# Feed-forward down projection as seven block products for four chunks

## The diff under test

Four chunks (a quad) are taken together. The hidden activations of a quad and its rows of the down weight are seen as 2x2 blocks (two halves of tokens by two pairs of chunks; two pairs of chunks by two halves of columns), and the block product is made with seven block products instead of eight, by Strassen's scheme in Winograd's form. Each of the seven has two tiles of 128x512 with two chunks, so 12 matmuls. There are five quads in each feed-forward; the last two chunks go the old way. VectorE makes four sums of hidden blocks a quad and splits seven operands; GpSimd makes four differences of weight blocks, of 128x1024 each. The seven products are added over the quads into seven accumulators, three of which are places in `x` and four in `partial`; these are mixed once at the end of each feed-forward by GpSimd (4 adds of 128x1024) and VectorE (4 adds). The down weights are loaded 1 MB at a time into `wd`, the gate and up units into four `raw` slots (three before), and the ring has five slots up to the output projection. The transposed memory rows are made once, stored in DRAM, and read back twice. The diff, cut to its core:

```diff
--- before.py
+++ after.py
@@ -59,8 +59,13 @@
 C_G = C_F + FOX_HEADS
 
 
+QUADS = 5
+LOOP = 15
+FFN_UNITS = 8 + LOOP * (QUADS - 1) + 13
+PRODUCTS = 7
...
-        h_hi = place("h_hi", [P, 2, SEQ], F32R, z_r)
-        h_lo = place("h_lo", [P, 2, SEQ], F32R, z_r + 4096)
+        op_hi = place("op_hi", [P, PRODUCTS, 2, SEQ // 2], F32R, z_r)
+        op_lo = place("op_lo", [P, PRODUCTS, 2, SEQ // 2], F32R, z_r + 14336)
+        s_12 = place("s_12", [P, 2, 2, SEQ // 2], F32, z_r + 28672)
...
+        def down_part(q):
+
+            c0, c1 = slice(0, HALF), slice(HALF, D)
+            return (wd[0][:, :, c0], wd[1][:, :, c0], wd[1][:, :, c1], t_1[:, :, :], t_2[:, :, :], wd[0][:, :, c1],
+                    wd[1][:, :, c0])[q]
+
+        def hidden_part(q):
+
+            a, b = slice(0, SEQ // 2), slice(SEQ // 2, SEQ)
+            return (hf[:, 0:2, a], hf[:, 2:4, a], s_34[:, 1, :, :], s_12[:, 0, :, :], s_12[:, 1, :, :], s_34[:, 0, :, :],
+                    hf[:, 2:4, b])[q]
...
+                    if m == 3:
+                        if f == 0:
+                            sp.wait_ge(xt_full, T_X1)
+                        else:
+                            sp.wait_ge(s_full, HEADS + MEM_HEADS)
+                        for h in range(2):
+                            sp.dma_start(wd[h][:, :, :], d[:, 2 * h:2 * h + 2, :]).then_inc(wd_in[h], 16)
+                with sp.Fori(0, QUADS - 1) as i:
+                    gate_up(first + LOOP_GATES[2], 6, i)
+                    gate_up(first + LOOP_GATES[3], 7, i)
+                    gate_up(first + LOOP + LOOP_GATES[0], 8, i)
+                    for h in range(2):
+                        sp.wait_ge(unit_lo, upto(product_unit(f, 0, 5 + h) + 1, i, LOOP))
+                        sp.dma_start(wd[h][:, :, :], d[:, bass.ds(i * 4 + (4 + 2 * h), 2), :]).then_inc(wd_in[h], 16)
+                    gate_up(first + LOOP + LOOP_GATES[1], 9, i)
...
+            def differences(f):
+
+                with pool.Fori(0, QUADS) as i:
+                    made = 4 * QUADS * f
+                    b11, b21, b22, b12 = down_part(0), down_part(1), down_part(2), down_part(5)
+                    pool.wait_ge(wd_in[0], upto(16 * QUADS * f + 16, i, 16))
+                    nc.gpsimd.tensor_tensor(t_1[:, :, :], b12, b11, ALU.subtract).then_inc(t_made, 1)
+                    pool.wait_ge(wd_in[1], upto(16 * QUADS * f + 16, i, 16))
+                    pool.wait_ge(t_made, upto(made + 1, i, 4))
+                    nc.gpsimd.tensor_tensor(t_2[:, :, :], b22, t_1[:, :, :], ALU.subtract).then_inc(t_made, 1)
+                    nc.gpsimd.tensor_tensor(b12, b22, b12, ALU.subtract).then_inc(t_made, 1)
+                    pool.wait_ge(unit_lo, upto(product_unit(f, 0, 1) + 1, i, LOOP))
+                    pool.wait_ge(t_made, upto(made + 2, i, 4))
+                    nc.gpsimd.tensor_tensor(b21, b21, t_2[:, :, :], ALU.subtract).then_inc(t_made, 1)
+
+            def mix_products(f):
+
+                e, last = partial[f], sums_base(f) + 14 * (QUADS - 1)
+                pool.wait_ge(sums, last + 10)
+                nc.gpsimd.tensor_tensor(e[:, 2, :, :], e[:, 2, :, :], e[:, 0, :, :], ALU.add).then_inc(acc_mixed, 1)
+                pool.wait_ge(acc_mixed, 4 * f + 1)
+                pool.wait_ge(tiles_mixed, 4 * f + 1)
+                nc.gpsimd.tensor_tensor(e[:, 0, :, :], e[:, 2, :, :], e[:, 1, :, :], ALU.add).then_inc(acc_mixed, 1)
+                pool.wait_ge(sums, last + 12)
+                nc.gpsimd.tensor_tensor(e[:, 3, :, :], e[:, 3, :, :], e[:, 2, :, :], ALU.add).then_inc(acc_mixed, 1)
+                pool.wait_ge(acc_mixed, 4 * f + 3)
+                nc.gpsimd.tensor_tensor(e[:, 1, :, :], e[:, 1, :, :], e[:, 3, :, :], ALU.add).then_inc(acc_mixed, 1)
+
+            def clear_acc(f):
+                nc.gpsimd.memset(partial[f][:, :, :, :], 0.0).then_inc(acc_zero, 1)
+
+            def memT_again():
+                for e, half in enumerate((memT_hi, memT_lo)):
+                    pool.dma_start(half[:, :, :].rearrange("p k m -> p (k m)"), memT_spill[e]).then_inc(memT_back, 16)
...
+            pool.wait_ge(xt_lo, T_X1)
+            for e, half in enumerate((memT_hi, memT_lo)):
+                pool.dma_start(memT_spill[e], half[:, :, :].rearrange("p k m -> p (k m)")).then_inc(memT_spilled, 16)
+            clear_acc(0)
+            differences(0)
+            mix_products(0)
+            pool.wait_ge(memT_spilled, 32)
+            pool.wait_ge(unit_used, product_unit(0, QUADS - 1, 6) + 1)
+            memT_again()
...
-            load_mem()
             load_gains(2)
+            pool.wait_ge(unit_used, U_G1 + 12)
+            memT_again()
...
+                def tile_of(n, q, bb, dst, start, stop):
+
+                    hi, lo = (r.rearrange("p (j c) -> p j c", j=2) for r in parts(n))
+                    for j in range(2):
+                        tok = slice(bb * P, (bb + 1) * P)
+                        mm = split_product(dst, op_hi[:, q, j, tok], op_lo[:, q, j, tok], hi[:, j, :], lo[:, j, :],
+                                           start and j == 0, stop and j == 1)
+                    return mm
+
+                def products(d, qs, i=None):
+
+                    for q in qs:
+                        n = product_unit(f, d, q)
+                        ready(n, i)
+                        pe.wait_ge(op_lo_done, upto(PRODUCTS * (QUADS * f + d) + q + 1, i, PRODUCTS))
+                        for bb in range(2):
+                            tile = 2 * q + bb
+                            evicted = tile - 3 if tile >= 4 else tile - 1 if tile < 2 else tile - 5
+                            pe.wait_ge(sums, upto(sums_base(f) + 14 * d + evicted, i, 14))
+                            mm = tile_of(n, q, bb, bank(4 + tile % 4), True, True)
+                            if bb == 0 or (f, d, q) == (1, QUADS - 1, 5):
+                                mm.then_inc(down_full, 1)
+                            else:
+                                mm.then_inc(unit_used, 1)
...
-                def down(n, pair, i):
-                    ready(n + 1, i * 6)
-                    pe.wait_ge(h_lo_done, i * 2 + (2 * pair + 2))
-                    for j in range(8):
-                        pe.wait_ge(sums, i * 8 + tile_sums(f, pair, j - 3))
-                        for m in range(2):
-                            mm = down_product(n, j, m)
-                        if j < 7:
-                            mm.then_inc(down_full, 1)
-                        else:
-                            mm.then_inc(unit_used, 2)
...
+                def closing(n, chunk):
+
+                    up, down = n + LAST_GATE[1], n + LAST_DOWN[1]
 
                     def up_half(p):
                         for m in range(2):
-                            ready(n + 4 + m)
-                            half_units(n + 4, 1, p, (m,), end_up)
-
-                    def down_part(j, units, hid, first, last):
+                            ready(up + m)
+                            half_units(up, 1, p, (m,), end_up)
+
+                    def end_tile(j, first=True):
                         for m in range(2):
-                            mm = down_product(units, j, m, hid, first, last)
-                        return mm
+                            mm = down_product(down, j, m, first)
+                        mm.then_inc(end_tiles, 1)
 
                     gate_up(0, n, chunk)
+                    products(QUADS - 1, range(5))
                     pe.wait_ge(h_full, chunk)
                     up_half(0)
-                    ready(n + 3)
-                    pe.wait_ge(h_lo_done, chunk)
-                    for p in range(2):
-                        for j in range(4 * p, 4 * p + 4):
-                            if p == 0:
-                                pe.wait_ge(sums, tile_sums(f, pair - 1, j + 5))
-                            else:
-                                pe.wait_ge(end_sums, j - 3)
-                            if j == 7:
-                                pe.wait_ge(end_lo_done, 3)
-                                for early in (4, 5):
-                                    down_part(early, n + 6, (end_hi, end_lo), False, True).then_inc(end_tiles, 1)
-                            down_part(j, n + 2, (h_hi, h_lo), True, False)
-                        ready(n + 7)
-                        pe.wait_ge(end_lo_done, 2 + p)
-                        for j in range(4) if p == 0 else (6, 7):
-                            down_part(j, n + 6, (end_hi, end_lo), False, True).then_inc(end_tiles, 1)
-                        if p == 0:
-                            up_half(1)
-
-                pair0, chunk0 = FF_PAIRS * f, 2 * FF_PAIRS * f
+                    products(QUADS - 1, (5,))
+                    ready(down + 1)
+                    pe.wait_ge(end_lo_done, 4)
+                    for j in range(4):
+                        pe.wait_ge(sums, last + 9 + j)
+                        end_tile(j)
+                    up_half(1)
```

(183 more changed lines are left out.)

406 lines of the change are left out of this document (237 added, 169 removed).

## The program it belongs to

```python
def swiglu(x, w_gate, w_up, w_down):
    return (jax.nn.silu(x @ w_gate) * (x @ w_up)) @ w_down

def reference(x, mem, ...):
    for l in range(DEPTH):
        x = layer_norm(ALPHA * x + 0.5 * swiglu(x, ffn1_w_gate[l], ffn1_w_up[l], ffn1_w_down[l]), ln1_g[l], ln1_b[l])
        x = layer_norm(ALPHA * x + hybrid_mixer(x, ...), ln2_g[l], ln2_b[l])
        x = layer_norm(ALPHA * x + memory_cross_attention(x, mem, ...), ln3_g[l], ln3_b[l])
        x = layer_norm(ALPHA * x + 0.5 * swiglu(x, ffn2_w_gate[l], ffn2_w_up[l], ffn2_w_down[l]), ln4_g[l], ln4_b[l])
    return x
```

## Baseline

| | us |
|---|---|
| median of 3 timed runs | 1281.01 |
| profiled execution, own time | 1277.36 |
| its span | 1275.4 |
| TensorE matmul busy | 1251.1 (98%) |
| VectorE busy | 728.7 (57%) |
| ScalarE busy | 470.6 (37%) |
| GpSimd busy | 86.5 (7%) |
| DMA, mean | 102 GB/s |
| granted TensorE clock, mean | 0.997 |

### Its profile

The page is one execution under the profiler, slowest core; times in us unless marked ns, Lnnn a source line. Parts: engine busy times, 40 slices in busy tenths (PEclk is TensorE's granted clock), DMA queues, the critical chain, the costliest instruction groups (busy, mean ns, idle before and its releaser), DMA issues.

```text
span 1275.4 us, 16480 instructions
## 1 busy us (share of the span) xinstructions
PE 1251.1 (98%) x6139; PEld 1051.0 (82%) x6139; DVE 728.7 (57%) x1030; ACT 470.6 (37%) x744; POOL 86.5 (7%) x123
## 2 busy tenths in 40 slices
PE   8999999999999999999999999999999999999997
PEld 7888888888888888888878878888888888888886
DVE  5555544545466676777754567554765555445445
ACT  5222222222235766476643335442422222222231
POOL 2000000000033100001010030002300000000002
PEclk9999999999999999999999999999999999999999
DMA  7433333333326422212273305213343333333311
GB/s 248 133 99 99 99 99 99 99 99 99 99 66 201 131 72 62 84 50 66 67 237 109 99 29 175 78 50 100 100 133 99 99 99 99 99 99 99 99 50 66
DMA packets 163563, 130.15 MB, mean 102 GB/s; under 512 B 5168, under 2 KB 150592, under 8 KB 163264
## 3 DMA queue, kind: packets, MB, share of 16 engines
q1 hardware_dynamic: 160016, 116.44, 30.5%
q0 software_dynamic: 3296, 13.11, 3.0%
q10 hardware_dynamic: 208, 0.01, 0.0%
HBM read 124.30 MB, written 5.24 MB: 102 GB/s over the span
## 4 chain that ended last, share of the span: by engine, by line
PE 89%; DVE 5%; ACT 2%; POOL 1%; DMA 1%; issue 1%; SPq 0%; POOLq 0%; DVEq 0%; ACTq 0%
PE bank L671 19%; PE bank L673 19%; PE bank L672 19%; PE banks_scores L671 9%; PE banks_scores L673 9%; PE banks_scores L672 9%; DVE ring_lo L1618 1%; PE bank L992 1%; PE bank L691 1%; DMA raw<-in_ffn_w_gate 1%; PE bank L1012 1%; ACT prob L1447 1%; DMA raw<-in_mem_w_k 1%; PE bank L1011 0%; PE banks_scores L962 0%
## 5 line engine op out<-in xcount | busy, mean ns | idle before, releaser
L1618 DVE TENSOR_TENSOR ring_lo<-raw,ring_hi 128x1024 fp32r<-128x1024 f32 x215 | 261.2, 1235 | 117.9 <-ACT ring_hi L1224 117.2
L1224 ACT ACTIVATE ring_hi<-raw 128x1024 fp32r<-128x1024 f32 x215 | 221.9, 1056 | 186.7 <-DMA raw<-in_ffn_w_up 87.4
L671 PE MATMUL bank<-xT_hi,ring_hi 128*128 128x512 f32 (+1 forms) x728 | 279.3, 384 | 2.6 <-DVE ring_lo L1618 2.4
L673 PE MATMUL bank<-xT_hi,ring_lo 128*128 128x512 f32 (+1 forms) x728 | 276.8, 380 | 0.0
L672 PE MATMUL bank<-xT_lo,ring_hi 128*128 128x512 f32 (+1 forms) x728 | 276.7, 380 | 0.0
L671 PEld LDWEIGHTS bank<-xT_hi,ring_hi 128*128 128x128 f32 x728 | 137.0, 188 | 27.7 <-issue 3.3
L673 PEld LDWEIGHTS bank<-xT_hi,ring_lo 128*128 128x128 f32 x728 | 136.9, 188 | 26.4
L672 PEld LDWEIGHTS bank<-xT_lo,ring_hi 128*128 128x128 f32 x728 | 137.0, 188 | 24.5
L671 PE MATMUL banks_scores<-xT_hi,ring_hi 128*128 128x512 f32 (+1 forms) x384 | 142.8, 372 | 0.0
L673 PE MATMUL banks_scores<-xT_hi,ring_lo 128*128 128x512 f32 (+1 forms) x384 | 142.6, 371 | 0.0
L672 PE MATMUL banks_scores<-xT_lo,ring_hi 128*128 128x512 f32 (+1 forms) x384 | 142.6, 371 | 0.0
(11 more groups left out here) (318 smaller groups left out, 1858.3 us busy)
## 6 DMA issues: line engine op xcount, KB each, us to landing
raw<-in_ffn_w_gate SPq DMA_DIRECT2D x44, 512.0 KB, 4.7
raw<-in_ffn_w_up SPq DMA_DIRECT2D x44, 512.0 KB, 4.3
raw<-in_ffn_w_down SPq DMA_DIRECT2D x44, 512.0 KB, 3.3
raw<-in_mix_w_in SPq DMA_DIRECT2D x34, 512.0 KB, 3.9
raw<-in_mem_w_k SPq DMA_DIRECT2D x8, 512.0 KB, 4.5
raw<-in_mix_w_out SPq DMA_DIRECT2D x8, 512.0 KB, 3.2
raw<-in_mem_w_v SPq DMA_DIRECT2D x8, 512.0 KB, 3.3
raw<-in_mem_w_q SPq DMA_DIRECT2D x8, 512.0 KB, 4.8
```

Of the source, the lines that this page charges most:

```text
L671: pe.matmul(dst, hi, mhi, start=start, stop=False)
L673: return pe.matmul(dst, lo, mhi, start=False, stop=stop)
L1224: nc.scalar.activation(dst, src, copy).then_inc(unit_hi, 1)
L1618: nc.vector.tensor_tensor(dst, src, hi.bitcast(F32), ALU.subtract).then_inc(done, 1)
```

## Measured

Run time went down by 1.2%.

The kernel after takes 1265.14 us (median of 4 runs, 1264.52 to 1265.32) against 1281.16 us before (4 runs); the ratio is 0.9882, with a 95% interval of 0.9868 to 0.9895. That is a gain of 16.0 us where 27 were forecast, and the time lies 1.1 us above the range given.

A forecast was written before the change was run, and what follows sets the result against it. TensorE was taken to bound the feed-forwards: 1281 us, less 27 for saved matmuls, less 2 for the transposes, plus 2 allowed for start, ring slot and mixing, gave 1254 us, range 1249 to 1264.

The forecast's parts named there:

- The saving of 27 us of TensorE work: Down projection: 84 matmuls a quad instead of 96, 120 fewer over ten quads at 0.225 us, 27.0 us off the path.
- 2 us for the memory rows' second transposes: Second transposes of the memory rows, 16 short matmuls, are no longer made: about 2 us more saved.
- The load on the other engines in the loops: Per quad of 62.2 us: VectorE 41 us (66%), ScalarE 23 us, GpSimd 10 us, so TensorE still bounds.
- the feared loss of 4 us in each of ten quads: Rival: stretched VectorE operations or late first-product operands stall each quad by 4 us, giving 1294 us; slower had 0.05.
- the boundary: After a quad's last gate unit: VectorE needs about 7.6 us before the first operand pair, TensorE has 10.8 us; should hold.
- The allowance of 2 us for the start, the lost ring slot and the mixing: 2 us added for the start, one ring slot less before the memory keys, and the mixing near the end.
- VectorE slowed by GpSimd: One cause in the 1294 us rival: VectorE's operations stretch while GpSimd streams, stalling each quad 4 us; slower had 0.05.

The follow-up runs named there:

- the order at the end: Changed kernel with the first block's last-norm deviation, standardizing and gain moved ahead of the last mixing add, split and hidden half: 1265.37 us, ratio 0.9884.

## Looking back

### Why the prediction was right in direction and wrong in size

The forecast was 1254 us (1249 to 1264), faster; the kernel took 1265.1 us, against 1281.2 us before. The main cause of the gain is the 120 matmuls that one block product of eight saves, and the main cause of the shortfall is the work of mixing the accumulators, which is done at two places where VectorE is the engine that others wait for: with all mixing adds cut to four columns the kernel took 1257.8 us, 7.3 us less (6.8 by the ratios to the kernel before).

- **The saving of 27 us of TensorE work: right.** The forecast was 276 matmuls a quad at 0.225 us, 62.2 us, on the path. In the loops after the change TensorE was busy for 62.20 of 62.20 us with 276 matmuls, at granted clock 1.00, and its busy time over the kernel fell from 1251.1 to 1225.2 us. Without mixing work and with two changes of order the kernel took 1253.4 us, a ratio of 0.9792 to before: 26.3 us less.
- **2 us for the memory rows' second transposes: fits the trace, not tested alone.** In the kernel before these 16 matmuls stand without a gap from 701.4 to 703.4 us, and none is left after. TensorE's busy time fell by 25.9 us where 29 were forecast for both savings, but it holds matmuls at a lower clock (0.50 from 385 to 390 us). In the run without mixing work and with both orders it fell by 27.8 us. No run put the transposes back alone.
- **The load on the other engines in the loops: right.** Forecast for a quad were 41 us of VectorE, 23 of ScalarE and 10 of GpSimd; measured 40.7 to 41.6, 20.9 to 21.4 and 9.9 to 10.9. TensorE had no gap in the windows of the loops (62.00 of 62.00 us in each), so the feared loss of 4 us in each of ten quads did not come. The forecast counted 2.2 us for a hidden chunk, which is two operations of 0.69 us; the boundary held either way.
- **The allowance of 2 us for the start, the lost ring slot and the mixing: this is the step that failed.** The mixing and the order of work around it measured 11.7 us (7.3 and 4.4, below). The start cost nothing (TensorE was busy 56.15 us of the first 60, and 55.24 before). But TensorE's idle time grew by 8.1 us around the end of feed-forward 1 and by 6.3 us at the end of the kernel. It was sized as a small rest beside a loop that was costed with care, when the two ends have another mix of work: five to seven products in a row, each giving VectorE one split (1.22 us) and two adds (1.2 to 1.3 us) in the 2.7 us of its 12 matmuls, then mixing adds, and no gate units to catch up in. From 310 to 350 us VectorE was busy for 39.67 of 40 us; TensorE still was for 39.64, and its waits came behind that, when VectorE had mixing left to do.
- **Mixing, 7.3 us.** VectorE's eight adds are 8 x 1.22 = 9.8 us of work. Three of the first four stand in its order between the last hidden chunk and the eviction that frees TensorE's banks, and two of the last four ahead of the last tiles of the kernel. Cutting GpSimd's eight adds alone gave 1264.1 us, not told apart from 1265.1; cutting VectorE's as well gave 1257.8. VectorE's alone were not cut. When VectorE was given GpSimd's adds too, the kernel took 1275.2 us, 10 us more for 9.8 us of work. That the two numbers are so close is chance: in the profiled executions TensorE idled 6.5 us more and was busy 5.0 us more with the same matmuls, as its clock was lower (at the 1.2 GHz level behind a wait of 7.8 us). That run adds no work on TensorE, so it shows too that VectorE, and not TensorE, set the pace of those stretches.
- **Ring slot and order, 4.4 us once the mixing is gone.** ScalarE stood 11.28 us before a weight copy until the last down product freed its ring slot, with the first step of the norm behind it; VectorE then idled 3.24 us and TensorE 5.0 us (2.2 before the change). With the two instructions exchanged these waits fell to 0.31 and 2.2 us. By itself the exchange gave 1264.1 us at a ratio of 0.9881, so no gain is shown; the order at the end alone gave 1265.4 us, none either. Both on top of the omitted mixing gave 1253.4 instead of 1257.8 us. How the 4.4 us divide between the two was not timed; by the two traces the last matmul comes 2.4 us earlier and the part behind it is 1.9 us shorter. It is still 2.1 us longer than before the change, and that is open. So is the share of the lost ring slot: that five slots instead of six made the copy wait is read from the code, and no run puts the sixth back.
- **VectorE slowed by GpSimd: seen, but no gain shown from its removal.** The forecast had it as a rival in the loops. There two low parts of 128x512 took 3.50 us beside a GpSimd difference (1.28 otherwise; from 254.4 us), and TensorE had no gap. After the result it was the favoured explanation of the ends. Three splits beside GpSimd's mixing took 8.92 us, and with GpSimd's adds cut to four columns they took 1.2 us each. The time did not move beyond its scatter: VectorE then waited for units and chunks that were not ready, its last adds came only 0.8 us earlier, and a lower clock (0.68 instead of 1.00 from 360 to 365 us) took that back. The Trainium skill, page "SBUF — State Buffer", section "Who interferes with whom", says that a VectorE instruction with two SBUF inputs contends with a GpSimd instruction that reads SBUF, and that one with at most one SBUF input, outside the modes that use both ports, does not. The trace agrees: splits of two SBUF operands stretched from 1.22 to about 3 us, while adds with one operand in PSUM stayed at 0.68 us with GpSimd at work beside them (342.6 us).

### What to carry to other kernels

When an algebraic saving is bought with extra work on another engine, cost the loop and then each stage end by itself, with that engine's share in that stretch: a loop at 67% left nothing to see, and the two ends, where the same work came with fewer gate units in between and with the final sums on top, took back 11 of 27 us. Before work is placed at a stage end, look at what stands behind it in the same engine's order (an eviction that frees a bank, the first step of a norm): here ScalarE's norm step had its input at 365.0 us and ran at 368.0, behind a copy that waited. A held-up instruction that looks bad in the trace is to be tested by taking it away: here the worst-looking one, 8.92 us for three splits of 1.22, moved the time by 1.1 us, inside the scatter. And where waits grow, look at the granted clock before a difference in time is put down to work alone.

### What the runs showed of the hardware

- GpSimd's adds of 128x1024 with operands in SBUF took 2.40 us beside an idle VectorE or one reading PSUM, and 3.27 to 5.05 us beside VectorE's splits and adds with two SBUF operands. Beside the add of 5.05 us (336.6 to 341.6 us) a split and a mixing add of VectorE kept their 1.23 us; beside the later ones three splits took 2.97 us each. So either engine can be the one that loses.
- With GpSimd's adds on VectorE, TensorE waited 7.8 us; the granted clock fell to the 1.2 GHz level within the wait, and behind it matmuls of 128x512 came 0.43 us apart instead of 0.23. In the changed kernel the wait of 5.0 us, which ended at 385.8 us, is followed by a clock of 0.50 up to 390 us.
- Nearly the same waits do not give the same clock each time: 1.5 and then 2.6 us of waiting left it at 1.00 from 360 to 365 us in the changed kernel, and at 0.71 in the run with ScalarE's two instructions exchanged.
